# The past projection of thirteen tiles in three fp16 passes, its left operand turned by DMA transposes

## The chip, the cores and the metric

The kernel runs on the 8 cores of one Trainium2 chip. One program runs on all of them, and the time is that of the slowest core, in microseconds. Three runs of the kernel before gave 416.77, 418.46 and 418.61 us (median 418.46).

## The reference

The reference is one encoder layer over 4096 frames of 1024 numbers. Three head groups read one normalised input projection; what matters here is the first, a gated linear attention whose state runs over the whole sequence:

```
h = rms_norm(x, g_norm);  proj = h @ w_in          # split into gq, gk, gv, gz, g_lr, sq, sk, sv, ...
log_a = log_sigmoid(g_lr @ w_a2 + b_a) / 16
b = cumsum(log_a within a chunk of 64);  b_end = b[last]
k_dec = gk * exp(b_end - b);  u = k_dec^T @ gv
state = exp(b_end) * state + u                      # over all chunks
o = q @ (k_dec^T v) + (q * exp(b_end)) @ state_before
```

The output of the three groups is gated, projected by w_out, added to x and normalised.

## The kernel before

Each core computes 512 frames of its own, in four tiles of 128. The state ahead of its frames it does not get from another core: it computes it from the past rows, going backwards, in `NEAR` = 15 tiles of 128 rows that are always done (i = 0 to 14) and up to 13 more that are skipped where no decay is left. The past needs only the columns gk and g_lr of the projection, 272 of them (`PAST_COLS`), whose weights lie as f32 in `w_pk` (8 blocks of 128 rows). The state itself is summed as G = x^T @ k_dec and multiplied by the gv weights once, at the end.

One past tile i passes through these steps, each a helper of the same name in the section of its engine:

- SP queue: `past_load(i)` brings the rows x_past[i] into `x_p[i % 2]` (it aliases `gates`); `past_load_turned(i)` brings the same rows, turned on the host, into `xT_p` (`hT_hi` and `hT_lo` by turns). Both are 512 KB in f32.
- ACT `past_square` sums the squares of a row; DVE `past_mean`, POOL `past_pow` make the row's scale (`p_rs`), POOL `past_key_scale` a second one (`p_krs`). ACT `past_high` writes the scaled row rounded to fp16, DVE `past_low` the rest in fp16, both into `x_split`.
- PE `past_project` and `past_project_rest`: the 8 f32 products of turned rows and `w_pk`, in two halves of four, into a bank of PSUM.
- DVE `past_low_rank` scales the 16 low-rank columns, PE `past_lrT` turns them, DVE `past_lrT` copies, PE `past_z` multiplies by w_a2.
- ACT `past_log`: Abs, Exp and Ln. DVE `past_la`: three operations. PE `past_cum`: the running sum of the log decays.
- ACT `past_key` copies and scales the 256 key columns, ACT `past_decay` is the Exp of the sum. DVE `past_kdec` multiplies the two and splits the product in fp16, DVE `past_nearer` carries the sum on.
- PE `past_sum(i, part)` for the four parts: 24 fp16 products of `x_split` and the split keys, into the banks of G.

The order of each engine is written out by hand. PE's iteration i is: past_sum(i-1, 0), past_lrT(i), past_sum(i-1, 1), past_z(i), past_sum(i-1, 2 and 3), past_project(i+1), past_cum(i), past_project_rest(i+1). Between the past's steps ACT and DVE measure and split the weights of the seven column groups KVL, SQ, GQK, XQZ, GV, GZ, SZ (`magnitudes`, `split_high`, `split_low`, `group_scale`), in a pattern of three iterations (g, phase = divmod(i, 3)).

Ahead of the loop stands the start: tile 0 and the first part of tile 1, the keys and values of the 256 memory tokens (PE `memory_keys`, `memory_row_scales`, `memory_values`; ACT `memory_rows`, `memory_row_scales`, `memory_values`; DVE `memory_row_means`, `memory_row_scales`, `memory_keys`), the halo tile and the angles of the rotary part. On PE, memory_values waits for DVE's memory_keys, which waits for ACT's memory_row_scales, and the loop waits for ACT's memory_values. All loads go out on the SP queue in the order of its program; a wait on SP holds back every load behind it.

Of the kernel before, what the change touches and what calls it, by code (L numbers as in the profile page):

```python
# [10 lines left out]
ALU = mybir.AluOpType  # L11
# [60 lines left out]
PAST_K_UP = 2.0 ** 4  # L72
PROB_UP, V_UP, K_UP, XQ_UP = (2.0 ** 14,) * 4
# [51 lines left out]
def build_kernel(nc, x, mem, pos, g_rows_in, w_groups, w_a2_b, g_gla, sinks, w_mem, w_out, g_final, x_past, x_past_t,  # L125
                 mem_t, w_past, core_masks, out):
    ctx = ExitStack()
    with ctx:
# [49 lines left out]
        small = sb("small", [P, 288])  # L178
# [3 lines left out]
        def column(n):  # L182
            used[0] += n
            assert used[0] <= 288
            return small[:, used[0] - n:used[0]]
# [21 lines left out]
        p_ss, p_ms, p_rs, p_krs = (column(2) for _ in range(4))  # L207
# [74 lines left out]

        mixT_first = w_pk_words[:, 0:D_MIX]
# [18 lines left out]
        split_buf = lambda i: 2 if i == 0 or i >= NEAR else i % 2  # L302
        xT_buf = lambda i: i % 2 if i < NEAR else 2
        kdec_buf = lambda i: i % 2 if i < NEAR else 1
        assert (NEAR - 1) % 2 == 0
# [144 lines left out]
        def _(sp):  # L450
# [12 lines left out]
            def past_load_turned(i):  # L463

                b, q = xT_buf(i), past

                if i > NEAR:
                    sp.wait_ge(q["ps"], i)
                elif i == NEAR:
                    sp.wait_ge(s["x_hi_s"], 1)  # L470
                    sp.wait_ge(s["x_lo_s"], 1)
                elif i >= 2:
                    sp.wait_ge(q["ps"], i - 1)
                sp.dma_start(xT_p[b], x_past_t[i]).then_inc(xT_past_in[b], 16)
# [41 lines left out]
            with far_tiles_needed(sp):  # L516
                for i in range(NEAR, PAST):
                    past_load_turned(i)
                    past_load(i)
            sp.wait_ge(s["state_steps"], G_SUM)  # L520
# [41 lines left out]
        def _(pool):  # L562
# [52 lines left out]
            def past_pow(i):  # L615

                q = past
                pool.wait_ge(q["mean"], i + 1)
                if i == 2:
                    pool.wait_ge(s["halo"], HALO_KV)  # L620
                wait(pool, q["lr"], i - 1)
                wait(pool, q["xlo"], i - 1)
                g.tensor_tensor(p_rs[:, i % 2:i % 2 + 1], p_ms[:, i % 2:i % 2 + 1], minus_half[:, 0:1], ALU.pow)\  # L623
                    .then_inc(q["rs"], 1)

            def past_key_scale(i):

                q, col = past, slice(i % 2, i % 2 + 1)
# [3 lines left out]
                wait(pool, q["k"], i - 1)  # L632
# [21 lines left out]
            for i in range(NEAR):  # L654
                if i + 1 < NEAR:
                    past_pow(i + 1)
                    past_key_scale(i + 1)
                if i == 0:
                    for b in range(MB):
                        memory_pow(b)  # L660
                if i == 2:
                    halo_rope()
                if i == NEAR - 3:
                    row_pow(Tile(0, 0))
            with far_tiles_needed(pool):
                for i in range(NEAR, PAST):
                    past_pow(i)
                    past_key_scale(i)
# [60 lines left out]
        def _(act):  # L729
# [76 lines left out]
            def past_square(i):  # L806
                q = past

                act.wait_ge(x_past_in[i % 2], x_landed(i))
                wait(act, q["mean"], i - 1)  # L810
                wait(act, q["ss"], i)
                a.activation(square_junk, x_p[i % 2], ACT.Square, accum_out=p_ss[:, i % 2:i % 2 + 1])\  # L812
                    .then_inc(q["ss"], 1)

            def past_high(i):
# [7 lines left out]
                wait(act, q["G"], i - 1)  # L823
                a.activation(x_split[split_buf(i)][:, 0, :], x_p[i % 2], ACT.Copy, scale=p_rs[:, i % 2:i % 2 + 1])\
                    .then_inc(q["xhi"], 1)

            def past_key(i):
# [3 lines left out]
                act.wait_ge(q["krs"], i + 1)  # L831

                act.wait_ge(q["lr"], i + 1)
                wait(act, q["kdec"], 3 * (i - 1))
                a.activation(k_p[:, i % 2, :], past_ps(i)[:, 0:GLA_KW], ACT.Copy, scale=p_krs[:, i % 2:i % 2 + 1])\
                    .then_inc(q["k"], 1)
# [56 lines left out]
            past_high(1)  # L893

# [4 lines left out]
            memory_row_scales()  # L899
            for part in range(PARTS):  # L900
# [5 lines left out]
                .then_inc(s["halo"], 1)  # L906
            memory_values()
# [14 lines left out]
            for i in range(1, NEAR):  # L922
                past_key(i)
# [5 lines left out]
                past_log(i)  # L929

                if i + 1 < NEAR:
                    past_square(i + 1)
# [4 lines left out]
                if i + 1 < NEAR:  # L937
# [1440 lines left out]
```

## Time and profile before

| what | value |
|---|---|
| runs | 416.77, 418.46, 418.61 us |
| the profiled execution | 418.75 us |
| its span (slowest core, core 0) | 417.0 us |
| spans of the eight cores | 412.9 to 417.0 us |
| mean granted TensorE clock | 0.991 to 0.998 |
| busy share of core 0 | PE 92%, DVE 64%, ACT 52%, POOL 12% |

The span goes from the first to the last instruction; launch and end lie around it, here 1.75 us. A busy share is an average over stages with different limits, so the stage of the past tiles, 46.8 to 160.5 us, is to be read by itself.

### The profile page before, as it was taken

The numbers are of one execution on the slowest core, as the hardware profiler recorded it, in microseconds if no ns is written. First come the engines' busy times: TensorE is split into PE (matmuls) and PEld (weight loads), VectorE is DVE, ScalarE is ACT, GpSimd is POOL, SyncE is SP. The second block draws the span as 40 slices with busy tenths as digits, with TensorE's granted clock in tenths as the row PEclk, the third lists the DMA queues.
The fourth block names the chain that finished last, engine by engine and source line by source line (L and its number), as shares of the span: only waits on it lengthen the run. The fifth ranks groups of instructions, "written<-read, shape, count | busy, mean of one in ns | idle before, by whom it ended". The sixth has DMA issues, their size and how long they took to land.

```text
span 417.0 us, 7036 instructions; the slowest of 8 cores (412.9 to 417.0 us)
## 1 busy us (share of the span) xinstructions
PE 385.5 (92%) x2509; PEld 241.2 (58%) x2509; DVE 268.5 (64%) x677; ACT 217.4 (52%) x388; POOL 50.2 (12%) x118
## 2 busy tenths in 40 slices
PE   0988989999999899999999999999999999998993
PEld 0666767777677666565555556455654555455531
DVE  0781366887878688587727825674558478984542
ACT  1156287887779878674166743632243473632110
POOL 4111012112101210011020101110110100012000
PEclk9998999999999999999999999999999999999998
DMA  7999953395667522203023230000058021001102
GB/s 172 309 296 295 323 183 101 108 321 178 204 252 260 194 85 122 97 11 126 27 101 103 101 102 2 2 0 2 2 201 303 1 103 50 2 2 50 52 3 97
DMA packets 12202, 51.53 MB, mean 124 GB/s; under 512 B 1777, under 2 KB 3842, under 8 KB 10114
## 3 DMA queue, kind: packets, MB, share of 16 engines
q1 hardware_dynamic: 12162, 51.03, 36.4%
q8 instruction: 22, 0.36, 0.4%
q14 instruction: 18, 0.15, 0.1%
HBM read 48.92 MB, written 2.10 MB: 122 GB/s over the span
## 4 chain that ended last, share of the span: by engine, by line
PE 73%; DVE 8%; issue 6%; SPq 6%; DMA 2%; ACT 2%; DVEq 0%; POOLq 0%; POOL 0%; ACTq 0%
PE proj L1880 49%; PE score L1880 10%; PE turn L1880 4%; PE decay_ps L1880 3%; DMA small<-core_masks 2%; SPq L492 2%; PE kv_ps L1880 2%; SPq L461 2%; DVE W L1216 1%; PE turn L2257 1%; PE score L2102 1%; PE turn L1889 1%; ACT decay L854 1%; DVE decay L1341 1%; PE turn L2279 1%
## 5 line engine op out<-in xcount | busy, mean ns | idle before, releaser
L1880 PE MATMUL proj<-W,hT_hi 128*128 128x512 f16 (+1 forms) x448 | 125.7, 365 | 0.0
L1880 PE MATMUL proj<-W,hT_lo 128*128 128x512 f16 (+1 forms) x224 | 81.7, 365 | 0.0
L1880 PEld LDWEIGHTS proj<-W,hT_hi 128*128 128x128 f16 x448 | 42.3, 98 | 44.6 <-issue 3.1
L1880 PE MATMUL proj<-w_pk,hT_hi 128*128 128x272 f32 x128 | 33.7, 410 | 10.3 <-DVE w_pk L1387 10.3
L1880 PEld LDWEIGHTS proj<-W,hT_lo 128*128 128x128 f16 x224 | 21.9, 98 | 23.2
L1880 PEld LDWEIGHTS proj<-w_pk,hT_hi 128*128 128x128 f32 x128 | 24.8, 200 | 15.2 <-issue 10.3
L1880 PE MATMUL turn<-w_pk,hT_lo 128*128 128x272 f32 x112 | 28.1, 394 | 0.0
L623 POOL TENSOR_TENSOR small<-small 128x1 f32<-128x1 f32 x15 | 12.7, 850 | 123.0 <-DVE small L1285 123.0
L1880 PE MATMUL proj<-W 128*128 128x512 f16 x120 | 26.6, 379 | 0.0
L1216 DVE SCALAR_TENSOR_TENSOR W<-scratch,small,W 128x512 f16<-128x512 f32 (+1 forms) x40 | 25.8, 685 | 0.0
L1880 PE MATMUL score<-gqk,W 128*128 128x256 f16 x168 | 22.5, 273 | 1.2 <-issue 0.9
L881 ACT ACTIVATE tanh_z<-proj,small 128x512 f32<-128x512 f32 (+1 forms) x12 | 7.4, 616 | 31.0 <-PE proj L1880 30.8
L1361 DVE SCALAR_TENSOR_TENSOR gates<-tanh_z,proj 128x512 f32<-128x512 f32 (+1 forms) x12 | 7.2, 599 | 24.9 <-ACT tanh_z L881 24.9
L1880 PEld LDWEIGHTS turn<-w_pk,hT_lo 128*128 128x128 f32 x112 | 20.5, 190 | 4.0 <-issue 0.3
L812 ACT ACTIVATE tanh_z<-gates 128x1024 f16<-128x1024 f32 x15 | 15.6, 1043 | 11.6 <-DMA gates<-x_past 11.6
L790 ACT ACTIVATE W<-scratch,small 128x1365 f32<-128x1365 f32 (+3 forms) x15 | 19.8, 1318 | 0.5
L1880 PEld LDWEIGHTS proj<-W 128*128 128x128 f16 x120 | 11.5, 98 | 13.8 <-issue 0.6
L1880 PEld LDWEIGHTS score<-gqk,W 128*128 128x128 f16 x168 | 15.2, 98 | 7.1 <-DVE gqk L1345 4.2
L803 ACT ACTIVATE W<-scratch,small 128x512 f16<-128x512 f32 (+1 forms) x25 | 15.5, 670 | 6.4 <-DVE small L1194 6.4
L997 ACT ACTIVATE x_hi<-W 128x512 f16<-128x512 f32 x8 | 5.0, 626 | 25.6 <-DVE W L1627 19.9
L1880 PE MATMUL score<-W 128*128 128x256 f32 x64 | 16.1, 413 | 2.3 <-DMA small<-core_masks 2.0
L1880 PE MATMUL proj<-W,w_pk 128*128 128x512 f32 x40 | 17.9, 597 | 0.0
(327 smaller groups left out, 742.5 us busy)
## 6 DMA issues: line engine op xcount, KB each, us to landing
scratch<-w_group SPq DMA_DIRECT2D x4, 2048.0 KB, 11.1
gates<-x_past SPq DMA_DIRECT2D x15, 512.0 KB, 5.4
w_pk<-w_out SPq DMA_DIRECT2D x5, 1024.0 KB, 4.9
hT_hi<-x_past_t SPq DMA_DIRECT2D x8, 512.0 KB, 4.3
W<-w_group SPq DMA_DIRECT2D x2, 2048.0 KB, 14.7
W<-w_out SPq DMA_DIRECT2D x2, 2048.0 KB, 8.5
hT_lo<-x_past_t SPq DMA_DIRECT2D x7, 512.0 KB, 7.2
W<-w_mem SPq DMA_DIRECT2D x2, 1024.0 KB, 16.9
```

Source lines behind the costliest of these rows:

```text
L461: sp.dma_start(x_p[b], x_past[i]).then_inc(x_past_in[b], 16)
L492: sp.dma_start(dst, source).then_inc(memw_in[1], 16)
L623: g.tensor_tensor(p_rs[:, i % 2:i % 2 + 1], p_ms[:, i % 2:i % 2 + 1], minus_half[:, 0:1], ALU.pow)\
L790: a.activation(junk, raw_rooms[RAW[g][0]][:, begin:end], ACT.Abs, scale=g_top, accum_out=w_parts[:, g, part:part + 1]).then_inc(s["w_sum_s ...
L803: a.activation(w_hi(g)[:, k, :], raw(g)[:, k, :], ACT.Copy, scale=block_scale(g, k))\
L812: a.activation(square_junk, x_p[i % 2], ACT.Square, accum_out=p_ss[:, i % 2:i % 2 + 1])\
L854: a.activation(decay[:], cum_ps, ACT.Exp).then_inc(q["dec"], 1)
L881: a.activation(tanh_z[:, 0:width], ps[:, cols], ACT.Tanh, scale=unscale_half[:, g:g + 1])\
L997: a.activation(y_junk[:, cols], y[t][:, cols], ACT.Square, scale=D ** -0.5, accum_out=y_ss[:, 2 * t + h:2 * t + h + 1]).then_inc(s["y_ss"], 1)
L1216: v.scalar_tensor_tensor(out=w_lo(g)[:, k, :], in0=raw(g)[:, k, :], scalar=block_scale(g, k), in1=w_hi(g)[:, k, :], op0=ALU.mult, op1=ALU. ...
L1361: v.scalar_tensor_tensor(out=gates[:, n.p, at:at + width], in0=tanh_z[:, 0:width], scalar=1.0, in1=ps[:, cols], op0=ALU.add, op1=ALU.mult) ...
L1880: return t_.matmul(o, lhsT=l, rhs=r, start=first, stop=last)
```

## The change

For tiles 2 to 14 (`WHOLE` = 2 tiles stay as they were) the projection is no longer 8 f32 products but 24 fp16 products: high by high, high by low, low by high.

- The turned rows are no longer loaded. `past_turn(i)` on the SP queue transposes the two fp16 halves in `x_split` by one DMA from SBUF to SBUF, 128 x 2048 fp16, into the buffers where the turned f32 rows lay. It waits for `past_high(i)` and `past_low(i)`.
- DVE's `split_past` scales `w_pk` by a power of two and splits it, block by block, in fp16: two small operations, then 8 pairs. It writes block k into the place of block k - 1 (block 0 into `gv`), so it waits for both f32 projections and each step for the one before.
- Rows are now needed scaled before the projection, so their work moves ahead by one to two tiles. The start gains `past_square(2)` (ACT, behind memory's squares and `past_high(1)`, ahead of the Sin operations and memory_row_scales), `past_square(3)` (ahead of the magnitudes of KVL), `past_high(2)` (ahead of memory_values), and on DVE `past_low(1)` (ahead of the memory's means), then behind memory_keys `past_mean(2)`, `past_mean(3)`, `split_past` and `past_low(2)`. In iteration i ACT now does `past_high(i+2)` behind `past_log(i)` and `past_square(i+3)` behind `past_decay(i)`; DVE does `past_low(i+2)` behind `past_la(i)` and `past_mean(i+3)`.
- On the SP queue `past_load(2)` now stands ahead of the 2 MB load of SQ and `past_load(3)` behind it; before, the turned tile 2 stood ahead of it and `past_load(2)` behind.
- `x_split` has three buffers in turn, the columns of row scales four. `past_key` and `past_key_scale` go away for tiles 2 to 13; `past_kdec` then reads the keys out of PSUM with a constant scale.

```diff
@@ sync
             def past_load_turned(i):
-                b, q = xT_buf(i), past
...
-                sp.dma_start(xT_p[b], x_past_t[i]).then_inc(xT_past_in[b], 16)
+                sp.dma_start(xT_p[i], x_past_t[i]).then_inc(xT_past_in[i], 16)
+            def past_turn(i):
+                b, q = xT_buf(i), past
...
+                sp.wait_ge(q["xhi"], i + 1)
+                sp.wait_ge(q["xlo"], i + 1)
+                sp.dma_start(xT_halves[b].rearrange("p a k r -> p (a k) r"), x_split[split_buf(i)].rearrange("p a d -> p (a d)"),
+                             transpose=True).then_inc(xT_past_in[b], 16)
...
-            sp.wait_ge(s["halo"], HALO_XT)
-            past_load_turned(2)
+            past_load(2)
             raw_load(SQ)
-            past_load(2)
+            past_load(3)
...
             raw_load(GQK)
+            past_turn(2)
             for i in range(3, NEAR):
-                past_load_turned(i)
-                past_load(i)
+                if i + 1 < NEAR:
+                    past_load(i + 1)
+                past_turn(i)
@@ scalar, start
             past_high(1)
+            past_square(2)
...
             memory_row_scales()
+            past_square(3)
             for part in range(PARTS):
                 magnitudes(KVL, part)
...
+            past_high(2)
             memory_values()
@@ scalar, loop
-                past_key(i)
+                if i < WHOLE or i == NEAR - 1:
+                    past_key(i)
...
                 past_log(i)
+                if i + 2 < NEAR:
+                    past_high(i + 2)
                 if i + 1 < NEAR:
-                    past_square(i + 1)
                     split_beside(i, 1)
...
                 past_decay(i)
-                if i + 1 < NEAR:
-                    past_high(i + 1)
+                if i + 3 < NEAR:
+                    past_square(i + 3)
@@ vector
+            def split_past():
+                dve.wait_ge(past["ps"], WHOLE)
...
+                for k in range(KD):
+                    halves = w_pk_halves(k)
+                    v.tensor_scalar(halves[:, 0, :], w_pk[:, k, :], past_w_scale, None, ALU.mult).then_inc(s["wpk_s"], 1)
+                    dve.wait_ge(s["wpk_s"], KD + 2 * k + 1)
+                    v.scalar_tensor_tensor(out=halves[:, 1, :], in0=w_pk[:, k, :], scalar=past_w_scale, in1=halves[:, 0, :],
+                                           op0=ALU.mult, op1=ALU.subtract).then_inc(s["wpk_s"], 1)
+                    dve.wait_ge(s["wpk_s"], KD + 2 * k + 2)
...
+            past_low(1)
             memory_row_means()
             memory_row_scales()
             memory_keys()
+            past_mean(2)
+            past_mean(3)
+            split_past()
+            past_low(2)
...
                 past_lrT(i)
-                past_low(i)
...
                 past_la(i)
+                if i + 2 < NEAR:
+                    past_low(i + 2)
@@ tensor
+            def past_products(i, blocks):
...
+                    mm(past_ps(i), x_hi_, w_hi_, k == 0, False)
+                    mm(past_ps(i), x_hi_, w_lo_, False, False)
+                    ins = mm(past_ps(i), x_lo_, w_hi_, False, k == KD - 1)
```

## Rows read from the trace of the kernel before

**Rows 1.** Busy time by stretch: start:end length, then PE, PEld, DVE, ACT, POOL.

```profile
56.80:157.00 100.20, 95.86 (x557) 71.63 (x558) 79.77 (x215) 79.70 (x144) 15.68 (x31) 1.00 0.57 191
161.24:164.01 2.77, 2.77 (x25) 2.35 (x25) 2.08 (x6) 2.73 (x5) 0.00 (x0) 1.00 0.00 0
```

**Rows 2.** The chain that ended last, its pieces: start, length, what.

```profile
78.80 1.83 PE turn L1880 x8
```

**Rows 3.** The timeline, PE at the start: start, length, engine, line, operation.

```profile
37.37 8.83 PE L1880 MATMUL score<-W 128*128 128x256 f32 x32 [2.05 <-DMA small<-core_masks]
46.77 0.83 PE L1880 MATMUL score<-gqk,x_in 128*128 128x256 f16 x6 [0.57 <-ACT mem_v L773]
```

**Rows 4.** The timeline, ACT at the start.

```profile
30.75 1.15 ACT L824 ACTIVATE W<-gates,small 128x1024 f16<-128x1024 f32 x1 [1.08 <-POOL small L623]
31.92 1.28 ACT L896 ACT_TABLE_LOAD   x1
35.37 0.38 ACT L766 ACTIVATE memT_k_lo<-decay_ps 128x256 f32<-128x256 f32 x1 [0.49 <-PE decay_ps L1939]
35.65 0.89 ACT L790 ACTIVATE W<-scratch,small 128x725 f32<-128x725 f32 x1
38.74 0.47 ACT L905 ACTIVATE qkv<-kv_ps,small 128x272 f32<-128x272 f32 x1
```

**Rows 5.** The timeline, the SP queue's issues at the start.

```profile
28.01 0.57 SPq L474 DMA_DIRECT2D hT_hi<-x_past_t  x1
28.63 0.64 SPq L452 DMA_DIRECT2D scratch<-w_group  x1
30.33 0.33 SPq L461 DMA_DIRECT2D gates<-x_past  x1
```

**Rows 6.** DMA issues of 27.6 to 34 us, last number: us to landing.

```profile
scratch<-w_group SPq DMA_DIRECT2D x1, 2048.0 KB, 16.3
hT_hi<-x_past_t SPq DMA_DIRECT2D x1, 512.0 KB, 10.5
...
gates<-x_past SPq DMA_DIRECT2D x1, 512.0 KB, 16.6
```

**Rows 7.** The timeline, DVE at the start of the loop.

```profile
47.75 0.28 DVE L1309 COPY lrT<-turn 16x128 f32<-16x128 f32 x1 [11.07 <-PE turn L1975]
47.96 1.26 DVE L1293 SCALAR_TENSOR_TENSOR W<-gates,small,W 128x1024 f16<-128x1024 f32 x1
50.80 0.90 DVE L1206 TENSOR_SCALAR W<-scratch,small 128x272 f16<-128x272 f32 x3
53.93 0.49 DVE L1216 SCALAR_TENSOR_TENSOR W<-scratch,small,W 128x272 f16<-128x272 f32 x1
```

**Rows 8.** The timeline of one iteration (i = 5), 80.5 to 88.6 us.

```profile
80.57 0.83 PE L1880 MATMUL score<-gqk,W 128*128 128x256 f16 x6
...
81.15 0.47 ACT L835 ACTIVATE gqk<-turn,small 128x256 f32<-128x256 f32 x1 [0.79 <-DVE p_lr L1302]
...
82.82 0.38 ACT L843 ACTIVATE la_e<-proj 128x256 f32<-128x256 f32 x1
...
84.01 1.04 ACT L812 ACTIVATE tanh_z<-gates 128x1024 f16<-128x1024 f32 x1
...
84.93 0.41 DVE L1316 SCALAR_TENSOR_TENSOR la<-proj,la_e 128x256 f32<-128x256 f32 x1
85.05 1.42 ACT L790 ACTIVATE W<-W,small 128x1365 f32<-128x1365 f32 x1
...
86.09 0.70 PE L1880 MATMUL proj<-la,after 128*128 128x256 f32 x2
...
86.83 0.38 ACT L854 ACTIVATE decay<-proj 128x256 f32<-128x256 f32 x1 [0.27 <-PE proj L1880]
87.25 0.42 DVE L1341 TENSOR_TENSOR decay<-gqk,decay 128x256 f32<-128x256 f32 x1 [0.49 <-ACT decay L854]
...
88.52 0.83 PE L1880 MATMUL score<-gqk,W 128*128 128x256 f16 x6
```

**Rows 9.** The loads of past rows (tile gates), all before 130 us: issue to landing.

```profile
DMA to landing us min/median/max: 3.4/5.4/16.9
```

More of the change, by code:

```diff
@@ L72 @@
 PAST_K_UP = 2.0 ** 4
+WHOLE = 2
 PROB_UP, V_UP, K_UP, XQ_UP = (2.0 ** 14,) * 4
@@ L177, in build_kernel @@
         cs = sb("cs", [P, 2, ROPE_HALF])
-        small = sb("small", [P, 288])
+        small = sb("small", [P, 304])
         used = [0]
@@ L206, in build_kernel, with past_col @@
         xq_un = column(2)
-        p_ss, p_ms, p_rs, p_krs = (column(2) for _ in range(4))
+        p_ss, p_ms, p_rs = (column(4) for _ in range(3))
+        p_krs, past_w_scale, past_lr_un = column(2), column(1), column(1)
+        def past_col(i):
+            return slice(i % 4, i % 4 + 1)
         past_top, past_all, past_pow, past_rec, past_k_scale, past_k_un = (column(1) for _ in range(6))
@@ L653, in _ @@
             past_key_scale(0)
-            for i in range(NEAR):
-                if i + 1 < NEAR:
[L656 to L661, printed above, removed]
+            past_pow(1)
+            past_key_scale(1)
+            for b in range(MB):
+                memory_pow(b)
+            for i in range(2, NEAR):
+                past_pow(i)
+                if i == 4:
                     halo_rope()
-                if i == NEAR - 3:
-                    row_pow(Tile(0, 0))
+            row_pow(Tile(0, 0))
             with far_tiles_needed(pool):
@@ L806, in past_square @@
             def past_square(i):
-                q = past
+                q, col = past, past_col(i)
                 act.wait_ge(x_past_in[i % 2], x_landed(i))
-                wait(act, q["mean"], i - 1)
+                wait(act, q["mean"], i - 3)
                 wait(act, q["ss"], i)
-                a.activation(square_junk, x_p[i % 2], ACT.Square, accum_out=p_ss[:, i % 2:i % 2 + 1])\
-                    .then_inc(q["ss"], 1)
+                a.activation(square_junk, x_p[i % 2], ACT.Square, accum_out=p_ss[:, col]).then_inc(q["ss"], 1)
             def past_high(i):
@@ L1280, in past_mean @@
             def past_mean(i):
-                q, col = past, slice(i % 2, i % 2 + 1)
+                q, col = past, past_col(i)
                 dve.wait_ge(q["ss"], i + 1)
-                wait(dve, q["rs"], i - 1)
+                wait(dve, q["rs"], i - 3)
                 v.tensor_scalar(p_ms[:, col], p_ss[:, col], 1.0 / D / X_UP ** 2, EPS / X_UP ** 2, ALU.mult, ALU.add).then_inc(q["mean"], 1)
@@ L1291, in past_low @@
                 dve.wait_ge(q["xhi"], i + 1)
-                wait(dve, q["G"], i - 1)
-                v.scalar_tensor_tensor(out=buf[:, 1, :], in0=x_p[i % 2], scalar=p_rs[:, i % 2:i % 2 + 1],
+                wait(dve, q["G"], i - 1 if i >= NEAR else i - 2)
+                v.scalar_tensor_tensor(out=buf[:, 1, :], in0=x_p[i % 2], scalar=p_rs[:, past_col(i)],
                                        in1=buf[:, 0, :], op0=ALU.mult, op1=ALU.subtract).then_inc(q["xlo"], 1)
@@ L1476, in _ @@
                 past_la(i)
+                if i + 2 < NEAR:
+                    past_low(i + 2)
                 if phase == 0:
                     group_bound(g)
-                if not last_near:
-                    past_mean(i + 1)
+                if i + 3 < NEAR:
+                    past_mean(i + 3)
                 if phase == 1:
@@ L1949, in memory_values @@
                     ins.then_inc(s["mem_pe"], 1)
+            def past_products(i, blocks):
+                if i == WHOLE:
+                    pe.wait_ge(s["wpk_s"], 3 * KD)
+                for k in blocks:
+                    if i < WHOLE:
+                        if i == 0:
+                            pe.wait_ge(s["wpk_s"], k + 1)
+                        ins = mm(past_ps(i), xT_p[i][:, k * P:(k + 1) * P], w_pk[:, k, :], k == 0, k == KD - 1)
+                        continue
+                    x_hi_, x_lo_ = (xT_halves[xT_buf(i)][:, a, k, :] for a in range(2))
+                    w_hi_, w_lo_ = (w_pk_halves(k)[:, a, :] for a in range(2))
+                    mm(past_ps(i), x_hi_, w_hi_, k == 0, False)
+                    mm(past_ps(i), x_hi_, w_lo_, False, False)
+                    ins = mm(past_ps(i), x_lo_, w_hi_, False, k == KD - 1)
+                return ins
             def past_project(i):
@@ L2047, in _ @@
                     pe.wait_ge(past["lrT"], NEAR)
-                    pe.wait_ge(past["k"], NEAR - 1)
                     x_turn(Tile(0, 0))
@@ L2056, in _ @@
                     past_project_rest(i + 1)
-            pe.wait_ge(past["k"], NEAR)
+            pe.wait_ge(past["k"], WHOLE + 1)
             pe.wait_ge(past["lr"], NEAR)
```

79 lines of the change are left out of this document (42 added, 37 removed).

## The prediction

> **What bounds the kernel now.** I read the busy times by stretch first, then the timeline of one iteration, then the timeline of the start. In the loop over the past tiles PE is busy 95.86 of 100.20 us, ACT and DVE 79.7 each [rows 1]. That looks like a PE bound, and the reader should not stop there. In iteration i = 5 [rows 8] PE begins the sums at 80.57 and the next ones at 88.52, 7.95 us later. Between lies a chain that passes from engine to engine: ACT begins Abs at 82.82 (Exp and Ln end about 84.1), DVE begins la at 84.93, PE the running sum at 86.09, ACT the decay at 86.83, DVE the keys at 87.25, and PE the next sums. PE fills its share of the chain's waiting with the projection. So a shorter projection only pays where PE, not ACT or DVE, is last at the running sum or at the next sums.
>
> At the start the bound is another one. PE works on the memory's values from 37.37, released last by a small DMA (memory_keys on DVE ended only 0.8 us earlier), and enters the loop at 46.77, released by ACT's copy of these values [rows 3]. DVE then sat idle for 11.07 us [rows 7], ACT has little to do between its rows of 38.7 and 46 us.
>
> **Products on PE.** A half of the f32 projection holds PE for 1.83 us [rows 2], a tile 3.66. The KVL projection, 24 fp16 products of the same 272 columns, takes 2.77 us [rows 1]. That is 0.9 us less per tile, 11.7 us over 13 tiles, if all of it were on the path. It is the upper bound of the gain in the loop; the lower is nothing.
>
> **The start, ACT.** past_square(2) now stands ahead of the Sin operations and of memory_row_scales. It needs the rows of tile 2. The queue works in order: the turned tile 2 issued at 28.01 landed 10.5 us later, at 38.5; the 2 MB of SQ behind it at 28.63 + 16.3 = 44.9; the rows of tile 2 at 30.33 + 16.6 = 46.9 [rows 5, 6]. The rows of tile 2 now take the place of the turned tile, so they land at about 38.5, SQ at 44.9, the rows of tile 3 at 46.5. ACT is through past_high(1) at 31.9 [rows 4] and waits from there to 38.5. Then in order:
> - square(2) with its read: 1.2 us, to 39.7. The Sin group with its two table loads took from 31.92 to about 35.0 [rows 4], some 3.3 us: to 43.0. memory_row_scales 0.4: 43.4, where it was at 35.7. Shift 7.7 us.
> - DVE's memory_keys, 0.8 us more: 44.4. PE's memory_values then start at 45.0 instead of 37.37 and take 8.83 us [rows 3]: to 54.0.
> - square(3) waits for its rows until 46.5: to 47.7. Three magnitudes at 0.89 plus a read of 0.2 [rows 4]: to 51.0. Halo copy 0.47: 51.5. high(2) 1.15: 52.7. So ACT is back for the values about when PE ends them, and the last copy ends at 54.5. PE enters the loop at about 54.9, 8.1 us later than before.
>
> **The start, DVE.** past_mean(3) waits for square(3), 47.7. split_past has 8 pairs: 0.30 and 0.49 us by the rows of 128x272 [rows 7], each with some 0.04 us for its wait, 0.87 a pair, 7.0 us, and 0.3 for the small ones: to 55.1. past_low(2), 1.26 us: to 56.4. Only now comes past_low_rank(1), which before was done ahead of DVE's long idle; the copy behind it ended that idle at 47.75 [rows 7]. Now it starts at about 57.3, 9.5 us later. In iteration 1 itself past_low(1), 1.26 us, no longer stands ahead of the scales of KVL for which ACT waited; of that I take back 0.6 us. **Start in all: +8.9 us**, from three chains (ACT, PE, DVE) that end within 1.5 us of each other, so that it does not hang on one figure. Nothing behind it makes up for it: the work after the loop is the same and PE is busy there throughout.
>
> **The steady loop.** ACT loses past_key, 0.47 us [rows 8], which delayed Abs by some 0.1 to 0.2 us through the split behind it. But between Ln and decay stood square, 1.04, and magnitudes, 1.42 [rows 8]; now high, 1.15 [rows 4], stands in place of square. ACT alone holds decay to 6.2 or 6.3 us after the sums began, where it is now (86.83 - 80.57 = 6.26). On DVE past_low, 1.26, leaves the place ahead of la and comes behind it: la can start 0.8 to 1.2 us sooner, and then DVE is at past_low and a split (0.73 us) when the decay is ready, with about 7.2 us of its own work plus 0.6 us of waiting for PE's turn in a tile. Iteration by kind, by adding these orders up: phase 2 (four tiles) 7.95 to 8.2; phase 1 (three) 8.6 to 8.75; phase 0 (four), where ACT has only 0.7 us beside high and PE was last, 0.5 shorter; iteration 13, which has neither high, square nor low any more, 1.1 shorter. Sum: +1.0 + 0.5 - 2.0 - 1.1 = **-1.6 us**. past_kdec out of PSUM: a scalar_tensor_tensor out of PSUM of the same 128x256 (la) took 0.41 us, past_kdec's first operation 0.42 [rows 8], so nothing. POOL and the four columns of scales: nothing, POOL has 15.68 us of work in 100 [rows 1].
>
> **The transposes.** The trace before has none. Each moves 512 KB, as a load of rows does; those landed in 3.4 us at best, 5.4 median, 16.9 behind big loads [rows 9]. Let L be the time from the end of past_low(i+2) to the landing. past_low ends about 6.05 us after the sums of iteration i began; the first half of the projection (1.4) must follow, then the running sum of iteration i+1, and 2.43 us after it the next sums begin (88.52 - 86.09) [rows 8]. Two iterations thus take at least 6.05 + L + 1.4 + 2.43 = 9.9 + L. Against 8.1 us each this costs nothing up to L = 6.3. With 3.4 it is free, with 16.9 an iteration takes 13.4 us and twelve of them cost 64 us. I take the median, 5.4, as nearest in size and queue, so zero, and keep a share for the other end. SP waits in past_turn for past_low; queued behind it are the load of rows two tiles on and the big weight loads. The loads of rows keep more than an iteration of slack; the weight loads move with the iteration that issues them.
>
> The rows bound a plain copy only. The Trainium skill ("DMA: Bandwidth & Descriptors", latency and other measured facts) gives 261 GB/s as the effective rate of a DMA transpose; by it 512 KB are an estimated 2.0 us of transfer, which would leave the sum as it is. Its page "VectorE: DVE Perf Modes" (the three transpose paths) gives 1309 ns for one 128x128 block by the DMA crossbar; 16 blocks one after another would be an estimated 21 us, and by it the sum would be 514 us. No run here shows either yet.
>
> **Sum.** 418.75 (the profiled execution, 0.3 above the median of the runs) + 8.9 - 1.6 = 426.0.
>
> **Rivals.**
> - Transposes late: L above 6.3. For it: a new kind of transfer, the only one whose lateness the loop pays for twice in two tiles. Against it: the size is that of a 5.4 us load. At L = 10 an iteration takes 9.95, twelve times 1.85 is 22 us: 448. PE would stand before the projection, released by a DMA.
> - Faster: PE is the bound in the loop after all. For it: its share of 95.86 in 100.20 us, and the waits of decay for PE. Then all 11.7 us come off, with 1.1 in iteration 13 and +8.9 at the start: 418.75 + 8.9 - 12.8 = 414.9. It decides from a gain of 0.75 us per tile on. Against it: ACT's order between Ln and decay alone keeps 6.2 us.
> - No change: half of the PE time comes back, 0.5 us a tile, 6 us more or less: about 420.
> - The start costs nothing (the rows of tile 2 land before 32): against the queue's order; part of the 0.15 below.
>
> **Chances.** 0.53 for 421 to 433, 0.22 for late transposes above that, 0.15 for faster, 0.10 for no change (416 to 421, mostly inside half a per cent). Half a per cent, 2.1 us, is about what can be told from no change. Faster 0.17, same 0.08, slower 0.75. The range of 8 in 10 reaches down into the faster rival and up to the one at L = 10: 413 to 452; the likeliest case alone is 421 to 433.
>
> **What would show it.** Right: ACT idle some 6 us ahead of a square, released by the DMA of x_past, at 32 us; memory_row_scales at about 43; PE idle some 9 us ahead of the memory's values and in the loop from about 55; iterations of 7.4 to 8.8 us with PE less busy; no wait of PE on a transpose. Wrong: the loop shorter than 104 us (then PE bound it), or the projection released by a DMA (then L decides).

## The result and the profile after

The changed kernel takes 471.66 us (median of 4 runs, 469.97 to 488.67); the kernel before, run beside it, 418.07 (416.77 to 418.61). The ratio is 1.129, 95% interval 1.124 to 1.134. The prediction said 426.0 us, 413 to 452: slower, as it was, but by 45.7 us too little. During the experiments one die often ran at a lower clock, under the kernel before too; the times below are of executions without that, or cores of the other die are read, unless a median is named.

The page of the changed kernel, slowest core:

```profile
span 469.6 us, 7218 instructions; the slowest of 8 cores (459.2 to 469.6 us)
PE 410.3 (87%) x2613; PEld 249.0 (53%) x2613; DVE 278.1 (59%) x695; ACT 214.0 (46%) x376; POOL 46.2 (10%) x105
PEclk9997766878667668689999999999999999999998
PE 64%; DMA 11%; DVE 11%; issue 7%; ACT 4%; SPq 2%; POOL 0%; DVEq 0%; POOLq 0%; ACTq 0%
```

The third line is the granted clock of TensorE in forty slices (tenths of 2.4 GHz), the last the chain that ended last. From the fourth slice to the eighteenth (35 to 211 us), in which the past tiles lie, the clock is down, and DMA and DVE hold 22% of the chain. Where the time went comes out of one row per iteration, PE's first sum of each tile on the timeline. "Entry" is the first sum of i = 1, as in [rows 3]. The core read is the slowest of its execution, for e12 and e13 the one with the shortest loop. The last column has the twelve iterations on all cores; in e4, e12 and e13 cores granted less than 0.93 over their span are left out.

| kernel | core | entry | iteration 1 | i = 2 to i = 14 (twelve iterations) | the same, over the cores |
|---|---|---|---|---|---|
| before | 0 | 46.77 | 10.04 | 98.99 | 99.0 |
| changed | 6 | 52.45 | 15.63 | 139.72 | 130.3 to 139.7 |
| keys' means moved (e1) | 5 | 55.72 | 14.60 | 122.87 | 117.6 to 123.1 |
| plain copies (e2) | 3 | 52.47 | 16.11 | 134.92 | 122.0 to 134.9 |
| before with three passes (e3) | 6 | 50.19 | 10.03 | 97.92 | 97.9 to 98.2 |
| e1, old start (e4) | 3 | 45.10 | 16.64 | 127.60 | 119.3 to 127.6 |
| e4, rows ahead (e5) | 1 | 45.36 | 18.46 | 114.43 | 106.1 to 114.4 |
| third buffer (e9) | 5 | 55.36 | 16.11 | 121.39 | 121.0 to 124.0 |
| e9 and e1 (e11) | 4 | 54.12 | 13.16 | 109.14 | 101.5 to 109.4 |
| e9, e1 and old start (e10) | 5 | 47.03 | 17.91 | 107.72 | 101.0 to 109.7 |
| e10, big loads in quarters (e12) | 1 | 44.88 | 14.17 | 99.90 | 99.9 to 106.0 |
| e10, plain copies (e13) | 6 | 44.38 | 17.33 | 100.05 | 100.1 to 103.2 |

From before to changed the start and iteration 1 cost 68.08 - 56.81 = 11.3 us, the twelve iterations 40.7. Together 52.0, of 52.6 that lie between the two profiled executions. Nothing is lost behind the loop.

Iteration i = 4 of the changed kernel on the timeline (start, length, engine, line, operation, idle time before and its releaser), with the SP queue's issues:

```profile
89.71 0.96 PE L1927 MATMUL score<-gqk,x_in 128*128 128x256 f16 x6 [0.19 <-DVE gqk L1386]
...
93.00 0.38 ACT L863 ACTIVATE la_e<-proj 128x256 f32<-128x256 f32 x1 [0.81 <-PE proj L1927]
...
94.82 1.15 ACT L844 ACTIVATE x_in<-gates,small 128x1024 f16<-128x1024 f32 x1 [0.54 <-PE kv_ps L1927]
...
97.29 0.36 ACT L874 ACTIVATE decay<-proj 128x256 f32<-128x256 f32 x1
97.44 2.00 SPq L492 DMA_TRANSPOSE hT_hi<-x_in  x1
97.56 1.04 ACT L830 ACTIVATE tanh_z<-gates 128x1024 f16<-128x1024 f32 x1
...
98.73 0.15 DVE L1309 TENSOR_SCALAR small<-small 128x1 f32<-128x1 f32 x1 [1.37 <-ACT tanh_z L830]
98.80 0.74 DVE L1240 SCALAR_TENSOR_TENSOR W<-scratch,small,W 128x512 f16<-128x512 f32 x1
...
99.46 0.42 DVE L1381 SCALAR_TENSOR_TENSOR decay<-proj,decay 128x256 f32<-128x256 f32 x1
99.53 0.88 SPq L474 DMA_DIRECT2D gates<-x_past  x1
...
100.24 0.43 DVE L1386 TENSOR_TENSOR gqk<-decay,gqk 128x256 f16<-128x256 f32 x1
```

The decay is ready at 97.65. DVE stands idle for 1.37 us, and the line that ends this is L1309, past_mean(7). It is 0.15 us of work, but it waits for ACT's square of tile 7, which ACT does behind the decay. Behind it in DVE's order are a split and only then the keys, 99.46. In [rows 8] the keys began 0.42 us after the decay began (86.83, 87.25); here it is 2.17. The Trainium skill ("Perfetto Trace Analysis", Tensor Engine Instruction) calls VectorE's execution queue strictly first in, first out; the rows agree, nothing of the keys starts while L1309 waits.

Two iterations later, i = 6, the same place with a late load:

```profile
110.82 1.07 SPq L465 DMA_DIRECT2D scratch<-w_group  x1
111.98 0.39 SPq L474 DMA_DIRECT2D gates<-x_past  x1
...
118.74 0.39 ACT L874 ACTIVATE decay<-proj 128x256 f32<-128x256 f32 x1 [0.30 <-PE proj L1927]
...
119.29 3.82 SPq L492 DMA_TRANSPOSE hT_hi<-W  x1
...
123.20 0.53 SPq L474 DMA_DIRECT2D gates<-x_past  x1
123.34 1.06 ACT L830 ACTIVATE tanh_z<-gates 128x1024 f16<-128x1024 f32 x1 [4.21 <-DMA gates<-x_past]
...
124.52 0.15 DVE L1309 TENSOR_SCALAR small<-small 128x1 f32<-128x1 f32 x1 [5.25 <-ACT tanh_z L830]
124.60 0.43 DVE L1381 SCALAR_TENSOR_TENSOR decay<-proj,decay 128x256 f32<-128x256 f32 x1
...
125.88 1.03 PE L1927 MATMUL score<-gqk,x_in 128*128 128x256 f16 x4 [4.52 <-DVE gqk L1386]
```

The rows issued at 111.98 stood behind 2 MB of weights issued at 110.82 and landed 11.3 us later. ACT waits for them, DVE's mean for ACT, the keys for DVE, PE for the keys: 5.5 us between a finished decay and its keys. One instruction couples a prefetch to the critical chain. The waits of 30 to 220 us in sum (total, times, longest):

```profile
ACT la_e L863 <- PE proj L1927: 35.9, 13, 4.9
PEld score L1927 <- DVE gqk L1386: 27.1, 12, 4.9
DVE small L1309 <- ACT tanh_z L830: 25.9, 12, 5.2
ACT tanh_z L830 <- DMA gates<-x_past: 14.3, 5, 5.0
```

No wait of PE on a transpose is among them. The longest row, ACT at Abs behind PE, turned out to be a follower: with means and rows mended (e11) it is 16.2 us in 13 cases.

One more term lies under all of this, PE's granted clock. Iteration 8 does the same work and meets no late load in the changed kernel (core 6) and on two cores of one execution of e9, which keeps the mean in front of the keys. The stretches are these, changed kernel first; the number after POOL is the granted clock:

```profile
139.15:149.53 10.38, 8.18 (x54) 5.83 (x54) 6.87 (x16) 6.51 (x11) 0.99 (x1) 0.81 0.44 66
133.47:143.19 9.72, 6.85 (x54) 5.22 (x54) 6.87 (x16) 6.52 (x11) 0.99 (x1) 1.00 0.27 44
128.29:140.47 12.18, 10.09 (x53) 6.68 (x54) 6.86 (x16) 6.51 (x11) 0.99 (x1) 0.72 0.47 87
```

DVE and ACT do the same in all three. At 0.72 PE is busy 10.09 us instead of 6.85, and the iteration takes 2.5 us longer; PE had stood idle for 2.43 us before it, and for 1.55 us before the one at 1.00. Inside the slow one the clock is granted at 0.50, the level of 1.2 GHz, from 131 to 135 us, and at 1.00, the level of 2.4 GHz, from 137 us on. In the changed kernel the iteration is granted 0.81 from end to end, and takes 0.7 us longer than at 1.00. In the changed kernel's profiled execution none of the iterations 1 to 13 was granted more than 0.81 on any of the eight cores, where e2, e7 and e9 are granted 1.00 in most iterations without a long wait. Eight of its iterations without a late load (on cores 0 and 5) are 0.5 to 1.0 us longer than the same ones there at 1.00, which makes an estimated 8 us over twelve. Cores 0 and 1 took 467.2 and 461.7 us in it, granted 0.91 over the span, and 458.9 and 451.5 us in another execution of the changed kernel, granted 0.95 and 0.96. So some 8 of the 53.6 us between the two kernels are this clock, and every difference to the changed kernel below has them in it. Why the changed kernel's executions had it is not shown.

### The profile page after: what moved, and what is told of

The parts are those of the page before. It is cut to its first block, busy times and chain, and to the rows that moved or that the text cites. A ratio compares the mean times of both kernels' runs of the same rounds, so it can differ in the third digit from the quotient of the medians.

```text
span 469.6 us, 7218 instructions; the slowest of 8 cores (459.2 to 469.6 us)
## 1 busy us (share of the span) xinstructions
PE 410.3 (87%) x2613; PEld 249.0 (53%) x2613; DVE 278.1 (59%) x695; ACT 214.0 (46%) x376; POOL 46.2 (10%) x105
## 2 busy tenths in 40 slices
DMA packets 37370, 51.54 MB, mean 110 GB/s; under 512 B 28609, under 2 KB 30674, under 8 KB 35282
## 4 chain that ended last, share of the span: by engine, by line
PE 64%; DMA 11%; DVE 11%; issue 7%; ACT 4%; SPq 2%; POOL 0%; DVEq 0%; POOLq 0%; ACTq 0%
PE proj L1927 43%; DMA gates<-x_past 9%; PE score L1927 8%; PE decay_ps L1927 4%; PE kv_ps L1927 3%; ACT tanh_z L830 2%; PE turn L1927 2%; DMA w_pk<-w_past 2%; DVE W L1240 1%; SPq L492 1%; ACT W L808 1%; DVE w_pk L1367 1%; DVE decay L1381 1%; PE turn L2314 1%; PE score L2159 1%
## 5 line engine op out<-in xcount | busy, mean ns | idle before, releaser
L1927 PEld LDWEIGHTS proj<-W,hT_hi 128*128 128x128 f16 x448 | 42.3, 98 | 44.7 <-issue 3.2
L1927 PE MATMUL proj<-w_pk,hT_hi 128*128 128x272 f16 (+1 forms) x163 | 30.1, 346 | 10.3 <-DVE w_pk L1428 10.3
L1927 PE MATMUL score<-gqk,W 128*128 128x256 f16 x120 | 20.6, 325 | 18.1 <-DVE gqk L1386 17.0
L1927 PEld LDWEIGHTS proj<-w_pk,hT_hi 128*128 128x128 f16 (+1 forms) x163 | 21.2, 131 | 17.5 <-issue 11.1
L1927 PE MATMUL turn<-w_pk,hT_lo 128*128 128x272 f16 (+1 forms) x142 | 25.7, 341 | 0.0
L1927 PEld LDWEIGHTS score<-gqk,W 128*128 128x128 f16 x120 | 12.6, 112 | 24.4 <-DVE gqk L1386 20.1
L863 ACT ACTIVATE la_e<-proj 128x256 f32<-128x256 f32 x15 | 5.7, 382 | 35.9 <-PE proj L1927 35.9
L821 ACT ACTIVATE W<-scratch,small 128x512 f16<-128x512 f32 (+1 forms) x25 | 15.5, 671 | 14.1 <-DVE small L1218 14.1
L1927 PEld LDWEIGHTS turn<-w_pk,hT_lo 128*128 128x128 f16 (+1 forms) x142 | 17.7, 126 | 6.2 <-issue 0.9
L1927 PEld LDWEIGHTS proj<-W 128*128 128x128 f16 x120 | 11.5, 98 | 13.8 <-issue 0.6
L1927 PEld LDWEIGHTS score<-W 128*128 128x128 f32 x64 | 13.4, 213 | 9.8 <-DVE memT_k L1301 7.2
```

Source lines behind the costliest of these rows:

```text
L821: a.activation(w_hi(g)[:, k, :], raw(g)[:, k, :], ACT.Copy, scale=block_scale(g, k))\
L863: a.activation(la_e[:], z_ps, ACT.Abs).then_inc(q["log"], 1)
L1927: return t_.matmul(o, lhsT=l, rhs=r, start=first, stop=last)
```

## The experiments

**First set: which wait.** My theory was the mean in front of the keys, with the start a second piece. Rivals: the transposes, the three passes themselves, and the lower clock.

*e1: the mean behind the keys* (and behind past_nearer).

```
-                if i + 3 < NEAR:
-                    past_mean(i + 3)
 ...
                 past_kdec(i)
                 past_nearer(i)
+                if i + 3 < NEAR:
+                    past_mean(i + 3)
```

> The changed kernel, with DVE's past_mean(i+3) moved behind past_kdec(i) and past_nearer(i). Theory (the wait in front of the keys): in the changed kernel DVE waited 25.9 us in the loop for ACT's square ahead of past_kdec, about 2.1 us in each of 12 iterations; with it gone the sums begin sooner, PE waits less and its granted clock in the loop (0.6 to 0.81) rises. Expected 25 to 35 us faster than the changed kernel, so 437 to 447 us. Rival (the rows come late: ACT waited 14.3 us for the DMAs of x_past in 5 iterations, and these still come behind the transposes): only the part that is not DMA goes, 10 to 14 us, 457 to 462 us. Rival (the transposes and their clock): no change within 3 us.

Median 458.93 us (457.6 to 458.9); ratio to before 1.088 (1.074 to 1.103). 12.7 us came back, an estimated 8 of them the clock, and the loop is 16.9 shorter. The 437 to 447 of the theory were missed; the rival with late rows has the number. The cause is there but it isn't the whole. The waits of 50 to 220 us in e1, and one case on the timeline:

```profile
PEld turn L2033 <- DVE p_lr L1327: 21.1, 7, 6.2
...
ACT tanh_z L830 <- DMA gates<-x_past: 17.3, 4, 6.4
```
```profile
109.38 5.61 SPq L492 DMA_TRANSPOSE hT_hi<-W  x1
...
115.22 1.06 ACT L830 ACTIVATE tanh_z<-gates 128x1024 f16<-128x1024 f32 x1 [6.37 <-DMA gates<-x_past]
...
116.40 0.15 DVE L1309 TENSOR_SCALAR small<-small 128x1 f32<-128x1 f32 x1 [5.59 <-ACT tanh_z L830]
...
117.44 0.23 DVE L1327 TENSOR_SCALAR p_lr<-turn,small 128x16 f32<-128x16 f32 x1
```

The rows are still late, and behind the moved mean now stands past_low_rank, for which PE waits 21.1 us in seven cases. The wait of the rows was moved, not removed.

*e2: the same DMA without the transpose* (`transpose=True` gone; the halves arrive unturned, in the same buffers, with the same waits).

> The changed kernel, but past_turn copies the two halves as they are instead of transposing them, same bytes, same waits; so the projection of tiles 2 to 14 multiplies untransposed rows. Theory (the wait in front of the keys is the cost, the transposes land in 4.8 us and are in time): within 5 us of the changed kernel, 467 to 474 us. Rival (the transposes hold the SP queue for 1.9 us each and delay the loads of rows behind them, which ACT then waits for): 10 to 20 us faster, 452 to 462 us.

465.77 us (465.0 to 466.8): 6 us less than the changed kernel, no more than the clock alone is worth (0.84 to 0.92 over the loop of e2's cores, 0.72 to 0.77 in the changed kernel's). The theory's 467 to 474 was missed by little, and the rival's 452 to 462 was not reached: a cost of the transposes as such does not show here. Their lines, for the buffer hT_hi, first in the changed kernel and then in e2 (issue in ns, then landing):

```profile
L492 SPq DMA_TRANSPOSE hT_hi<-W x5: 1897/2742/3822, 56.0 to 197.6; - x5
...
DMA to landing us min/median/max: 4.3/4.8/6.1
```
```profile
L492 SPq DMA_DIRECT2D hT_hi<-W x5: 465/471/526, 56.5 to 194.7; - x5
...
DMA to landing us min/median/max: 2.9/3.2/4.5
```

*e3: the kernel before, its loads and its order, with 24 fp16 products* in place of the 8 f32 ones.

```
+                    if i >= 2:
+                        three(i, k)      # 3 fp16 products of the low half of tile i - 1
+                        continue
```

> The kernel before, with nothing of the new order: only the 8 f32 products of tiles 2 to 14 are replaced by 24 fp16 products of the same shape, on operands that are there anyway (the low halves of the tile before), so the projection of these tiles and all that follows from it are other numbers; the test for far tiles is set so that they are skipped as before. It shows what the shorter products alone are worth. Theory (a chain over all engines bounds the iteration, PE only fills its waits): 0 to 3 us faster than before, 415 to 418 us. Rival (PE bounds the loop): 9 to 12 us faster, 406 to 409 us. Rival (PE with gaps is granted a lower clock): slower than before by 3 us or more.

421.57 us, with the kernel before at 419.36 and 421.92 on the same chip. In its twelve iterations:

```profile
60.22:158.14 97.92, 86.39 (x643) 62.91 (x643) 79.02 (x212) 79.00 (x142) 15.97 (x31) 1.00 0.55 192
```

PE is busy 86.39 us where it was 94.66 in before's 98.99, and the loop gains 1.1 us. The products were never the bound: in this order the three passes save no more than about 1 us.

*e4: e1 with the start in the old order* (squares 2 and 3, low(1) and low_rank(1) back in their old places).

> As e1, and the start as before as far as it goes: square(2) behind memory_row_scales instead of ahead of the Sin operations, square(3) behind memory_values, past_low(1) behind memory's row scales, past_low_rank(1) ahead of split_past, past_mean(3) in iteration 1. Theory (the start cost 6 to 9 us of its own): 5 to 9 us faster than e1. Rival (the start is absorbed later): within 2 us of e1.

Median 456.28 us (453.5 to 460.2). The one execution in which all cores were granted 0.94 or more took 453.5, 4 to 5 us less than e1: at or just under the lower end of the 5 to 9 expected. By the means of the cores PE enters the loop 9.0 us earlier than in e1, but iteration 1 takes 2.9 more and the other twelve 1.5 more. In iteration 1 a wait shows that the changed kernel does not have: PE at the projection of tile 2, on the timeline of e4, core 3,

```profile
55.74 0.86 PE L1930 MATMUL proj<-gv,hT_hi 128*128 128x272 f16 x3 [5.88 <-DMA hT_hi<-W]
```

for the transpose that is queued behind the 2 MB of GQK. What arrives early at a late transfer waits for it.

**Second set: the rows.** After e1 the theory was that x_past lands late since its load is issued only when the halves of a tile are done.

*e5: e4 with the row load ahead of the transpose on the SP queue.*

```
-                if i + 1 < NEAR:
-                    past_load(i + 1)
+                if i + 2 < NEAR:
+                    past_load(i + 2)
                 past_turn(i)
```

> As e4, and on the SP queue each load of rows stands ahead of the transpose that waits for the same past_low, so it is no longer behind 2 us of issuing it, nor behind the big weight load that follows. Theory (after the wait in front of the keys the late rows are the next cost: ACT waited 15.6 us for the DMAs of x_past in 3 iterations of e4): 12 to 18 us faster than e4, 438 to 444 us, and the mean granted clock above 0.97. Rival (the clock is low for another reason): only 3 to 6 us faster.

442.33 us (440.9 to 443.4), inside the expectation: 14 us from e4's median. What is late next is the other transfer:

```profile
49.24 6.33 SPq L492 DMA_TRANSPOSE hT_hi<-W  x1
...
104.91 7.78 SPq L492 DMA_TRANSPOSE hT_hi<-W  x1
```
```profile
PEld proj L1931 <- DMA hT_hi<-W: 13.3, 3, 5.9
```

Issued right behind a load, a transpose holds the SP queue for about 4 us, and up to 7.8, instead of 1.9 to 2.7, and PE now does wait for it.

*e6: the changed kernel with 14 idle fp16 products of zeros per iteration on PE*, to keep the engine busy.

> The changed kernel, plus 14 fp16 products of 128x256 with a right side of zeros on PE behind each second half of the projection, where PE then waits; they add zeros to the first part of G. Theory (PE's idle time in each iteration lowers its granted clock, which stretches every product and the chain with it): with the gap filled the granted clock in the loop rises from 0.6 to 0.81 to near 1, and although PE does more the kernel is faster by 8 to 20 us, 452 to 464 us. Rival (the clock is low for another reason, or the products cost what they take): the same or slower by up to 14 x 0.11 x 13 = 20 us.

469.41 us (468.7 to 471.7), 2.3 less than the changed kernel. The loop in the changed kernel, and in e6 (the number after POOL is the granted clock):

```profile
56.30:207.80 151.50, 124.96 (x690) 82.85 (x688) 85.58 (x229) 78.44 (x137) 11.42 (x18) 0.71 0.55 136
```
```profile
56.45:206.18 149.73, 122.24 (x873) 91.40 (x872) 85.92 (x230) 78.61 (x139) 11.41 (x18) 0.89 0.58 134
```

The clock rises from 0.71 to 0.89 and the stretch is the same within 1.8 us, so the theory's 8 to 20 us did not come. This does not clear the clock of cost. The products take time themselves (e8), and a like rise shows without them: 0.84 over the twelve iterations of e2's core 3 and 0.92 over those of e9's core 5. What e6 shows is that these fourteen products do not pay; what the clock costs is read from the three stretches further up.

*e7: the changed kernel's order and transfers, with 8 f32 products* in place of the passes.

> The changed kernel with its order, waits, transposes and split, but the projection of tiles 2 to 14 is again 8 f32 products, on operands that are there anyway (the memory's keys and values), so these tiles' projection is other numbers; the test for far tiles is set so that they are skipped as before. Theory (the order costs the time, the shorter products gain nothing): within 5 us of the changed kernel, perhaps faster since PE has shorter gaps and a higher clock: 462 to 474 us. Rival (the three passes gain 0.9 us a tile in this order too): 10 to 12 us slower, 481 to 484 us.

467.59 us (median 479.55), far from the rival's 481 to 484. With e3 this splits the change: the order and the transfers cost nearly all of it, with either kind of product. A few us for the f32 products can hide behind the clock, which was 0.88 to 0.96 in the loop here.

*e8: e5 with e6's filler.*

> e5 with the filler of e6. Theory (clock): faster than e5 by 3 to 10 us if e5's clock in the loop is still below 0.95, otherwise slower by up to 5 us.

445.51 us in one execution (median 454.04), against 440.9 to 443.4 for e5. With fewer waits the filler costs some 3 us.

**Third set: rows a tile earlier, and what is left.**

*e9: the changed kernel with a third buffer of rows*, so that the load of tile i + 2 is released by tile i - 1.

```
-        x_p = [gates[:, 0, 0:D], gates[:, 1, 0:D]]
+        x_p = [gates[:, 0, 0:D], gates[:, 1, 0:D], qkv[:].rearrange("p a b -> p (a b)")[:, 0:D]]
 ...
+            past_load(4)
             past_turn(2)
```

> The changed kernel with a third buffer for the loaded rows (in qkv, unused until tile 0), so that rows are loaded one tile further ahead and each load stands on the SP queue behind the transpose of the tile before; the wait of DVE's past_mean in front of the keys and the start stay as in the changed kernel. Theory (of the time lost in the loop 14 us is rows that land late, 12 to 14 us the square in front of the keys): 10 to 16 us faster than the changed kernel, 455 to 461 us. Rival (late rows are only what shows of the wait of e1): within 4 us of it.

458.11 us (455.5 to 459.3), ratio 1.087 (1.067 to 1.106): 14 us less, the number expected, but an estimated 8 of them are the clock, so that the rows alone gave some 5 to 6.

*e10: e9, e1 and the old start; e11: e9 and e1 alone.*

> e9 with the moves of e4: past_mean behind the keys and the start in its old order. Theory: all waits on DMAs that were seen are gone, iterations take the 7.2 to 7.9 us that e5 showed where no DMA was late (against 8.0 to 8.9 before), so the loop is 5 to 9 us shorter than before's 107 and the kernel 0 to 8 us faster than before on the same chip. Rival (the start still costs 2 to 4 us and big loads still delay a transpose): 0 to 8 us slower than before.

> e10 with the start of the changed kernel. Theory (square(2) waiting for its rows in front of the memory's work costs 5.7 us, split_past and past_low(2) in front of the low-rank columns 3 us more): 6 to 10 us slower than e10. Rival (the start's cost is hidden): within 2 us.

e10 436.69 and 435.94 us, e11 438.96 and 439.94. Mean and rows together give 32 us, the start 3 more, where e11's expectation had 6 to 10. The expectation for e10, within 8 us of before, failed: 15 to 16 us were left over the 420.86 of the kernel before on the same chip. The SP queue of e10, core 5:

```profile
95.84 1.90 SPq L493 DMA_TRANSPOSE hT_lo<-W  x1
97.79 1.13 SPq L466 DMA_DIRECT2D scratch<-w_group  x1
99.01 0.40 SPq L475 DMA_DIRECT2D gates<-x_past  x1
104.01 5.30 SPq L493 DMA_TRANSPOSE hT_hi<-W  x1
```
```profile
113.34 0.86 PE L1932 MATMUL proj<-gv,hT_hi 128*128 128x272 f16 x3 [3.71 <-DMA hT_hi<-W]
```

The transpose at 104.01 meets 2 MB of weights and 512 KB of rows ahead of it, holds SP for 5.30 us and lands 9.3 us after its issue (the longest of its buffer), and PE waits 3.71 us at the projection. This iteration, i = 7, takes 13.6 us. One other is long, i = 9 with 12.1 us, against 7.5 to 8.9 for the rest; in it PE waits for no transpose. It is granted 0.72, where core 6 of the same execution does i = 9 in 9.3 us at 1.00.

*e12: e10 with the 2 MB loads of the loop cut in quarters*, at most two behind each transpose, and GQK behind the first transpose.

```
+                if i == 6:
                     split_through(sp, KVL)
-                    raw_load(XQZ)
+                    raw_load(XQZ, (0, 1))
+                if i == 7:
+                    raw_load(XQZ, (2, 3))
```

> e10, with the 2 MB weight loads inside the loop cut into quarters, at most two of them behind each transpose, and the load of GQK behind the first transpose instead of ahead of it. In e10 the iterations of 7.1 to 8.6 us are broken by three or four of 10 to 18 us, in which PE waits for a transpose that lies in the queue behind a 2 MB load (issue 5.3 instead of 1.9 us, landing 10 instead of 4.8). Theory (big loads ahead of a transpose are all that is left): these go, 14 to 17 us less than e10, 419 to 423 us, no faster than before, since its iterations are no shorter than before's. Rival (the three passes pay once nothing else is late): 408 to 416 us. Rival (the transposes slow everything behind them): 430 us or more.

428.70 us in one execution (median 437.30), before 420.33: slower than the 419 to 423 expected. The twelve iterations of core 1, and of core 4:

```profile
59.05:158.95 99.90, 84.00 (x642) 62.99 (x643) 78.54 (x210) 71.04 (x125) 8.93 (x18) 1.00 0.76 191
```
```profile
56.13:162.09 105.96, 85.98 (x642) 63.63 (x643) 78.73 (x210) 71.17 (x125) 8.92 (x18) 0.98 0.78 182
```
```profile
PE proj L1942 <- DMA hT_hi<-W: 5.9, 3, 3.1
```

Core 1 runs the loop nearly as fast as before (98.99), at full clock; on core 4 PE still waits 5.9 us for three transposes (the last fence), which are the 6 us between the two. On cores 5 and 7 iteration 12 takes 11.4 us at 0.70 instead of 8.9 at 1.00. So quarters make the broken iterations rarer and do not remove them on every core, and iteration 1 takes 14.2 instead of 10.0.

*e13: e10 with plain copies.*

> e10 with plain copies of the halves instead of transposes (the projection of tiles 2 to 14 then multiplies untransposed rows). Theory (the queue, not the kind of transfer, makes them late): within 4 us of e10, 432 to 440 us. Rival (a transpose is slower to issue and to move): 8 to 16 us faster than e10.

Median 438.35 us; the cores granted 0.97 or more span 421.8 to 429.0 us over the five executions, where e10's span 423.2 to 434.9: some 5 us less, between theory and rival. Core 6 needs 100.05 us for the twelve iterations, with the big loads whole. Iteration 7, which takes 9.6 to 15.5 us on the cores of e10, takes 8.6 to 9.1 here on cores 4 to 7. So it is the transpose behind a big load that breaks this iteration in e10, not any 512 KB transfer there. Iteration 9 stays at 11.9 to 12.1 us on three of the four cores, granted 0.71 to 0.72 and with no wait of PE on a DMA, and takes 9.3 on core 6 at 1.00: that one is the clock. Iteration 1 stays long (17.3): there PE waits even for a copy, which lands after 8.0 us behind GQK.

No version beats the kernel before.

## Why the prediction missed

- **The steady loop, -1.6, was +40.7.** This is the term that failed: 42.3 of the 45.7 us. The prediction added up ACT's order and DVE's order one by one. For ACT it was right: 6.3 us from the sums to the decay, in e9's iteration 8 at 1.00. It did not ask who on DVE waits for the square behind the decay. past_mean(i + 3) does, ahead of the keys. Moving it gave 12.7 us alone (e1), with the clock's 8 in them, and 18.6 with the rows a tile earlier (e9 to e11). The shortest of each of the twelve iterations in e2 and e9, where the mean is in front, add up to an estimated 112.1 us; with it behind, e13's core 6 takes 100.05, and before 98.99. So the mean in front is worth an estimated 12 us of loop by itself.
- **"The loads of rows keep more than an iteration of slack" failed.** The reordering gave high and square earlier places, and the load of rows two tiles on is issued only behind the transpose. From low(i) to the square that needs those rows there is about one iteration, 8 us; in it fit 2 us of issue of the transpose and a landing of 5.7 at the median, but not one of 11.3 behind weights. A tile more of lead gave 19.5 us with the mean moved (e1 to e11), and alone 14 (e9) with the clock's 8 in them. Either wait hides the other: alone each gives little, both together 32 us, an estimated 24 without the clock.
- **The clock was a term that the prediction left out.** It takes PE's products from rows at 1.00, and none of its rivals has a lower clock. An iteration granted 0.70 to 0.73 takes 2.5 to 2.8 us more than the same at 1.00 (i = 8 in e9, i = 9 in e10 and e13), and the changed kernel's 0.81 costs the estimated 8 us.
- **The start, +8.9, was +11.3.** The signs are there: ACT idle 4.96 us ahead of the square of tile 2, row_scales' copy at 41.48, PE at the values at 42.70. PE's entry moved by 5.7 and not 8.1, since the chain through row_scales was 2 us shorter than added up. But DVE's chain, which was put at 9.5 us less 0.6, decided, and it came to 8.8: the copy of iteration 1, at 47.75 in [rows 7], on the timeline after:

```profile
56.55 0.28 DVE L1333 COPY lrT<-turn 16x128 f32<-16x128 f32 x1 [0.47 <-PE turn L2033]
```

From there to the next sums are 11.5 us instead of 9.1, so that the stage ends 11.3 later. In these 2.4 us the mean in front of the keys is at work already (decay begun at 64.91, keys at 66.82). What was not foreseen is how little the old order gives back, 3 to 5 us (e4, e10): with it, PE is sooner at the projection of tile 2 than the transpose, which waits behind GQK.
- **The transposes: L = 5.4 for a bound of 6.3.** Measured 4.8 at the median, at most 6.1 in hT_hi, and in the changed kernel's slowest core PE never waits for one: right. But it was right by luck in part, since the other waits make this kernel's iterations long; with iterations of 8 us landings reach 9.3 (e10) and 11.0 us (e5), and the quarters of e12 gave 7.6 us. The Trainium skill's 1309 ns for one 128x128 block ("VectorE: DVE Perf Modes", the three transpose paths) had been taken 16 times, an estimated 21 us. That sum is not borne out: one DMA of 16 blocks landed in 4.8.
- **The products: right in the main.** The gain of 11.7 us stayed off the path; e3 gains 1.1 in the loop, less than the 2.0 put down for phase 0, and e7 with the f32 products is not slower by anything that the clock does not cover.
- **The rival "transposes late", up to 448,** named a released projection as its sign. It did not occur in the changed kernel, so the time above 448 must not be credited to it: other waits hid it.

From changed to before, in the order of the steps: mean 12.7 (an estimated 8 of it the clock), rows 19, start 3, big loads in quarters 7.6, rest 8 to 9. (The chips differ by some 2 us for the kernel before, 418.1 and 420.3.) In the rest are iteration 1 (4 us on core 1), transposes on single cores (core 4) and the clock (cores 5 and 7); that these are all of it was not shown, since it rests on one execution of e12. No experiment holds the clock fixed, so its share is read from like iterations and not shown by a run of its own.

## What to carry to other kernels

When a step is moved on one engine, follow every semaphore that it signals to the waiting instruction, and read what stands behind that one in its engine's order: a tiny operation for a tile three steps ahead can stop the chain of this tile. A prefetch whose issue waits on the work of the loop has a slack to be counted in numbers, from its release to its use, against its slowest landing and not its median. When a fix moves a wait instead of removing it, look next at the next transfer in the same queue: it was that here twice (e5, e10). And before two kernels are subtracted, compare one iteration with the same work in both: the granted clock beside it says whether the difference is the change's.

## What the runs showed of the hardware

- A DMA transpose of 128 x 2048 fp16 held the SP queue for 1.9 to 3.8 us (median 2.7, buffer hT_hi) where the plain copy of the same bytes held it 0.47, and 2.9 to 7.8 us when a load had just been issued (e5); the loads behind it wait that long. It landed in 4.8 us at the median, the copy in 3.2. The Trainium skill ("Advanced Engine Details and Errata", X-Bar Transpose) has transposes on this chip as fast as regular DMAs; here the shortest issue was longer by 1.4 us and the median landing by 1.6.
- The packets of the whole kernel went from 12202 to 37370 for the same 51.5 MB.
- The granted clock was 0.72 to 0.77 over the twelve iterations of the changed kernel's cores, 0.86 on core 5 of e1 and 1.00 on core 1 of e12. It is a cost: iteration 8 of e9 took 9.72 us at 1.00 and 12.18 at 0.72, after PE had stood idle for 1.55 and for 2.43 us.
